# First panel in two halves ahead of X, eight columns of the vectors ahead of X, and matmuls of zeros while TensorE waits

## The edit

SyncE's first loads come in another order: the first half of panel 0 (blocks k = 0 to 3, 256 KB), the eight columns of the vectors that hold `g_attn` (4 KB), X's first part, the second half of panel 0, the rest of X, panel 1, the early constants, panel 2, the other 362 columns of the vectors, panel 3. ScalarE and VectorE split panel 0 by halves, the first ahead of X's first block, or of its `h_lo`, the second after the second block. TensorE begins panel 0 with its first half and waits for the second ahead of k = 4. From the moment the tile `p_cmp[0]` is cleared, TensorE multiplies it by itself fourteen times (128 x 128 floats, float32, into a bank that nothing reads at that time). Two uses of semaphores are merged, so that counts shift by 16.

```diff
@@ -460,14 +460,18 @@
 
     @block.sync
     def _(sp):
-        sp.dma_start(vec[:], a["vectors"]).then_inc(in_v, 16)
         for n, (f, g) in enumerate(X_PARTS):
+            if n == 0:
+                sp.dma_start(raw[:, 0, 0:4, :], a["panels"][0][:, 0:4, :]).then_inc(sem("first_half_landed"), 16)
+                sp.dma_start(vec[:, 0:KT], a["vectors"][:, 0:KT]).then_inc(in_x[0], 16)
             sp.dma_start(X[:, f:g, :], a["x"][:, f:g, :]).then_inc(in_x[n], 16)
             if n == 0:
-                sp.dma_start(raw[:, 0], a["panels"][0]).then_inc(landed[0], 16)
+                sp.dma_start(raw[:, 0, 4:8, :], a["panels"][0][:, 4:8, :]).then_inc(landed[0], 16)
+        sp.dma_start(raw[:, 1], a["panels"][1]).then_inc(landed[1], 16)
         sp.dma_start(cst[:, 0:C_EARLY], a["consts"][:, 0:C_EARLY]).then_inc(in_c, 16)
-        for u in range(1, RING):
-            sp.dma_start(raw[:, u], a["panels"][u]).then_inc(landed[u], 16)
+        sp.dma_start(raw[:, 2], a["panels"][2]).then_inc(landed[2], 16)
+        sp.dma_start(vec[:, KT:V_ALL], a["vectors"][:, KT:V_ALL]).then_inc(in_v, 16)
+        sp.dma_start(raw[:, 3], a["panels"][3]).then_inc(landed[3], 16)
         if total > RING:
             with sp.Fori(1, total // RING) as i:
                 for u in range(RING):
@@ -490,8 +494,8 @@
 
 
         gp.wait_ge(sem("rel_rows"), 2)
-        gp.dma_start(scratch_t, r8[:]).then_inc(sem("rel_placed"), 16)
-        gp.wait_ge(sem("rel_placed"), 16)
+        gp.dma_start(scratch_t, r8[:]).then_inc(sem("rows_stored"), 16)
+        gp.wait_ge(sem("rows_stored"), 16)
         for n in range(8):
             gp.wait_ge(used, done(AT["q3"] + n))
             gp.dma_start(scratch_r[:, n * REL_ROWS:(n + 1) * REL_ROWS, :],
@@ -533,7 +537,7 @@
         fox_keys(0)
         gp.dma_start(w2k[:], a["w2k"]).then_inc(sem("w2_loaded"), 16)
         gp.dma_start(w2v[:], a["w2v"]).then_inc(sem("w2_loaded"), 16)
-        gp.wait_ge(sem("rows_stored"), 16)
+        gp.wait_ge(sem("rows_stored"), 32)
         bias_rows(0)
         bias_rows(1)
         for n in range(2):
@@ -591,7 +595,7 @@
         for h in range(H2):
             gp.wait_ge(sem("o_factor"), h + 1)
             gp.dma_start(scratch_f[h], factor[:, h % 2, :]).then_inc(sem("rows_stored"), 16)
-            gp.wait_ge(sem("rows_stored"), 16 * (h + 2))
+            gp.wait_ge(sem("rows_stored"), 16 * (h + 3))
             gp.wait_ge(sem("factor_loaded"), 16 * h) if h else None
             gp.wait_ge(sem("o_normed"), h - 1) if h >= 2 else None
             src = bass.AP(tensor=scratch_f.tensor, offset=h * T, ap=[[0, P], [1, T]])
@@ -697,12 +701,14 @@
 
         act.wait_ge(setup, 1)
         act.activation(row_max[:, 0, 0:1], p_cmp[0][:, 0, 0:1], ACT.Copy)
-        act.wait_ge(in_v, 16)
+        act.wait_ge(sem("first_half_landed"), 16)
+        act.activation(w_hi[:, 0, 0:4, :], raw[:, 0, 0:4, :], ACT.Copy)
         for f in range(KT):
-            act.wait_ge(in_x[X_PART_OF[f]], 16)
+            act.wait_ge(in_x[X_PART_OF[f]], 16 if f else 32)
             act.activation(h_hi[:, f, :], X[:, f, :], ACT.Copy, scale=vcol("g_attn", f)).then_inc(n_hi, 1)
-            if f == 0:
-                first_hi(0)
+            if f == 1:
+                act.wait_ge(landed[0], 16)
+                act.activation(w_hi[:, 0, 4:8, :], raw[:, 0, 4:8, :], ACT.Copy).then_inc(hi_ready, 1)
         first_hi(1)
         for f in range(KT):
             act.wait_ge(n_acc, f - 1) if f > 1 else None
@@ -711,6 +717,7 @@
                 first_hi(2)
         first_hi(3)
         act.wait_ge(in_c, 16)
+        act.wait_ge(in_v, 16)
         act.activation(row_max[:, 0, 0:1], eps, ACT.Sqrt)
         act.wait_ge(n_sum, 1)
         act.activation(rs1[:], ps[:, 4, :], ACT.Sqrt, scale=1.0 / D, bias=eps).then_inc(n_rms, 1)
@@ -1193,13 +1200,17 @@
         for b in range(3):
             dve.memset(p_cmp[b][:], 0.0)
         dve.memset(blk_f[:].rearrange("p j (g c) -> p (j g) c", c=CW)[:, :, NCB:CW], 0.0).then_inc(setup, 1)
-        dve.wait_ge(in_v, 16)
+        dve.wait_ge(in_x[0], 32)
         for f in range(KT):
             dve.wait_ge(n_hi, f + 1)
+            if f == 0:
+                dve.tensor_tensor(w_lo[:, 0, 0:4, :], raw[:, 0, 0:4, :], w_hi[:, 0, 0:4, :].bitcast(F32), ALU.subtract)
             dve.scalar_tensor_tensor(h_lo[:, f, :], X[:, f, :], vcol("g_attn", f), h_hi[:, f, :].bitcast(F32),
                                      ALU.mult, ALU.subtract).then_inc(n_lo, 1)
-            if f == 0:
-                panel_lo(0)
+            if f == 1:
+                dve.wait_ge(hi_ready, 1)
+                dve.tensor_tensor(w_lo[:, 0, 4:8, :], raw[:, 0, 4:8, :], w_hi[:, 0, 4:8, :].bitcast(F32), ALU.subtract)\
+                   .then_inc(lo_ready, 1)
         panel_lo(1)
         for f in range(KT):
             dve.wait_ge(n_sq, f + 1)
@@ -1211,6 +1222,7 @@
             if f == 3:
                 panel_lo(2)
         panel_lo(3)
+        dve.wait_ge(in_v, 16)
         dve.wait_ge(n_rms, 1)
         chain(dve.reciprocal(rs1[:], rs1[:]))
 
@@ -1798,7 +1810,7 @@
                 return
             h = w // 2
             dve.wait_ge(sem("exp2_done"), 2 * (w + 1))
-            dve.wait_ge(sem("rows_stored"), 16 * h) if h >= 2 else None
+            dve.wait_ge(sem("rows_stored"), 16 * (h + 1)) if h >= 2 else None
             dve.reciprocal(factor[:, h % 2, :], row_sum[:, h % 2, :]).then_inc(sem("o_factor"), 1)
 
         def by_token(t):
@@ -2071,10 +2083,12 @@
 
         def project(n, out, ready=False, inside=None):
 
-            pe.wait_ge(lo_ready, n + 1)
+            pe.wait_ge(lo_ready, n + 1) if n else None
             for k in range(KT):
                 if ready:
                     pe.wait_ge(n_lo, k + 1)
+                if n == 0 and k == 4:
+                    pe.wait_ge(lo_ready, 1)
                 hi, lo = w_hi[:, n % RING, k, :], w_lo[:, n % RING, k, :]
                 pe.matmul(out, hi, h_hi[:, k, :], start=k == 0, stop=False, skip_group_check=True)
                 pe.matmul(out, hi, h_lo[:, k, :], start=False, stop=False, skip_group_check=True)
@@ -2140,6 +2154,10 @@
                                 start=True, stop=True)
             ins.then_inc(sem("cmp_folded"), 1)
 
+        pe.wait_ge(setup, 1)
+        zeros = p_cmp[0][:].rearrange("p t c -> p (t c)")
+        for n in range(14):
+            pe.matmul(ps[:, 7, 0:P], zeros, zeros, start=True, stop=True)
         for n, name in enumerate(PROJ[:NONE]):
             if name[0] == "c":
                 compress(n)
```

## The program it belongs to

```python
def first_block(x, ...):
    h = rms_norm(x, g_attn[l])          # x: 1 x 512 x 1024
    z = h @ w_in[l]                     # split into q, k, v, gates of both branches
    ...
    o_fox = fox_attention(...)
    o_nsa = nsa_attention(...)
    merged = sigmoid(g_a) * (o_fox @ w_br_fox[l]) + sigmoid(g_b) * (o_nsa @ w_br_nsa[l])
    x = x + merged @ w_out[l]
    h = rms_norm(x, g_mlp[l])
    x = x + square(relu(h @ w_ff1[l])) @ w_ff2[l]
    return rms_norm(x, g_final)
```

## Where the time went without the edit

| | |
|---|---|
| time, median of 3 runs | 1702.37 us (1701.43 to 1702.43) |
| profiled execution, its own time | 1701.97 us |
| its span | 1700.2 us |
| TensorE busy | 1620.6 us, 95% of the span |
| VectorE busy | 1110.1 us, 65% |
| ScalarE busy | 715.8 us, 42% |
| chain that ended last | TensorE 77%, VectorE 13%, ScalarE 5% |

### Profiler output for the unedited kernel

One profiled execution on the slowest core, in us unless ns is written; L12 is line 12 of the kernel. 1 busy time (PEld: TensorE's weight loads), 2 busy tenths in 40 slices (PEclk: granted clock), 3 DMA queues, 4 the chain that ended last, 5 costly groups with the idle time before them and its releaser, 6 DMA issues.

```text
span 1700.2 us, 21980 instructions
## 1 busy us (share of the span) xinstructions
PE 1620.6 (95%) x7956; PEld 1337.8 (79%) x7956; DVE 1110.1 (65%) x1700; ACT 715.8 (42%) x1232; POOL 164.8 (10%) x188
## 2 busy tenths in 40 slices
PE   7999989998999999999989999998999899999997
PEld 5887777767788888888867778887779788888886
DVE  6666787875666666753676579998666644444356
ACT  5436866664443232322443244455533432232232
POOL 0121200000300000000003960000000000000000
PEclk9999999998999999999999999999999999999998
DMA  4456511112635555532313222122333233333233
GB/s 161 163 177 176 128 38 51 56 52 64 245 98 201 208 173 209 174 123 63 99 56 118 87 63 62 63 47 54 104 107 93 73 95 99 99 99 94 92 100 98
DMA packets 50002, 185.45 MB, mean 109 GB/s; under 512 B 6953, under 2 KB 9257, under 8 KB 47489
## 3 DMA queue, kind: packets, MB, share of 16 engines
q1 hardware_dynamic: 39600, 136.76, 25.4%
q0 software_dynamic: 10320, 47.62, 8.9%
HBM read 174.85 MB, written 6.87 MB: 107 GB/s over the span
## 4 chain that ended last, share of the span: by engine, by line
PE 77%; DVE 13%; ACT 5%; issue 3%; DMA 1%; SPq 0%; ACTq 0%; DVEq 0%
PE ps L2017 17%; PE ps L2018 16%; PE ps L2019 16%; PE ps L2079 2%; PE ps L2081 2%; PE ps L2080 2%; PE ps L2261 1%; PE ps L2427 1%; PE ps L2428 1%; PE ps L2429 1%; PE ps L2263 1%; PE ps L2262 1%; ACT w_hi L681 1%; DVE w_lo L1187 1%; PE ps L2222 1%
## 5 line engine op out<-in xcount | busy, mean ns | idle before, releaser
L2017 PE MATMUL ps<-h_hi,w_hi 128*128 128x512 f32 x832 | 329.6, 396 | 9.8 <-DVE h_lo L1685 3.7
L2019 PE MATMUL ps<-h_hi,w_lo 128*128 128x512 f32 x832 | 324.4, 390 | 0.0
L2018 PE MATMUL ps<-h_lo,w_hi 128*128 128x512 f32 x832 | 324.3, 390 | 0.0
L1187 DVE TENSOR_TENSOR w_lo<-raw,w_hi 128x1024 fp32r<-128x1024 f32 x181 | 228.0, 1262 | 110.4 <-ACT w_hi L681 84.6
L614 ACT ACTIVATE w_hi<-raw 128x1024 fp32r<-128x1024 f32 x125 | 131.4, 1052 | 168.1 <-DMA raw<-in_panels 168.0
L2017 PEld LDWEIGHTS ps<-h_hi,w_hi 128*128 128x128 f32 x832 | 156.3, 188 | 50.1 <-DVE h_lo L1685 5.8
L2018 PEld LDWEIGHTS ps<-h_lo,w_hi 128*128 128x128 f32 x832 | 156.3, 188 | 33.3 <-issue 1.9
L2019 PEld LDWEIGHTS ps<-h_hi,w_lo 128*128 128x128 f32 x832 | 156.3, 188 | 32.6
L2017 PE MATMUL ps<-f_hi,w_hi 128*128 128x512 f32 x408 | 164.9, 404 | 0.0
L2018 PE MATMUL ps<-f_lo,w_hi 128*128 128x512 f32 x408 | 159.4, 391 | 0.0
L2019 PE MATMUL ps<-f_hi,w_lo 128*128 128x512 f32 x408 | 159.2, 390 | 0.0
(11 more groups left out here) (422 smaller groups left out, 3312.3 us busy)
## 6 DMA issues: line engine op xcount, KB each, us to landing
raw<-in_panels SPq DMA_DIRECT2D x252, 512.0 KB, 3.5
wm<-in_w_mod POOLq DMA_DIRECT2D x16, 1536.0 KB, 8.4
scratch_r<-scratch_t POOLq DMA_DIRECT2D x8, 320.0 KB, 5.1
kd<-k_hi POOLq DMA_DIRECT2D x16, 128.0 KB, 2.6
kd<-k_lo POOLq DMA_DIRECT2D x16, 128.0 KB, 3.8
bias<-scratch_c POOLq DMA_DIRECT2D x8, 256.0 KB, 3.6
bias<-scratch_r POOLq DMA_DIRECT2D x8, 256.0 KB, 2.9
X<-in_x POOLq DMA_DIRECT2D x1, 2048.0 KB, 9.7
```

The source lines that it names most:

```text
L1187: dve.tensor_tensor(w_lo[:, n % RING], raw[:, n % RING], w_hi[:, n % RING].bitcast(F32), ALU.subtract)\
L2017: pe.matmul(out, w_hi[:, u, b, :], hi[:, k, :N], start=start, stop=False)
L2018: pe.matmul(out, w_hi[:, u, b, :], lo[:, k, :N], start=False, stop=False)
L2019: ins = pe.matmul(out, w_lo[:, u, b, :], hi[:, k, :N], start=False, stop=stop)
```

## On the chip

The edit hardly moved the run time (-0.25%).

The changed kernel takes 1696.89 us (median of 8 runs, 1695.68 to 1698.42), the kernel before 1701.1 us (8 runs, 1699.61 to 1702.43): a ratio of 0.9975 (95% interval 0.9964 to 0.9986), a gain of 4.2 us where 2.7 us were forecast. The profiled execution has a time of 1698.42 us and a span of 1696.6 us, against 1701.97 and 1700.2 us before.

A forecast was written before the change was run, and what follows sets the result against it. The prediction took the start as bound first by loading, then by TensorE. Panel 1 starting at 16.3 instead of 19.0 us gains 2.7 us, kept to the end: 1699.7 us, between 1697.8 and 1701.7.

The forecast's parts named there:

- the gain at the start, set against 1702.37 us, gives the end within 2 us: Whole kernel: 2.7 us won at panel 1's start stays won to the end, giving 1699.7 us, between 1697.8 and 1701.7.
- The slow stretch should fall on the zeros: TensorE's start: zeros run from about 1.5 us for about 6 us or somewhat more, taking the slow step; then data sets the pace.
- panel 1's remainder: VectorE, ahead of panel 1: remainder takes 1.23 us, is done at 16.2, so panel 1 starts at 16.3 instead of 19.0 us.
- The bound of the gain: Start of panel 1: gain at most about 3.3 us, where panel 1 would follow panel 0 at once.
- The way to the other side: Panel 0: slow step returns in gaps, end past 19 us; short packets delay X by some microseconds; 1706 us, slower 0.07.
- 4 KB instead of 185 KB are worth 0.45 us: Loads ahead of X: fewer vector bytes at about 410 GB/s; ScalarE's last six conversions of X start at 9.9 instead of 10.38.
- The constants' term: Loads ahead of panel 1: 228 KB of constants within 409 KB less, 1.0 us together; panel 1 lands at about 13.8 instead of 14.84.
- Panel 0 in halves starts TensorE earlier, but is not what ends last: Panel 0 on TensorE: halves bring an earlier start but do not set the end; no size given.

## Afterwards

### Why the prediction was wrong in the time and met the start by two errors

**The main cause.** Of the 4.2 us the traces show 2.69 at the place of the change: panel 1 begins at 16.33 us instead of 19.02. The order of the loads brings them. With only that order (eight columns of the vectors first, the constants behind panel 1, panel 0 whole, no zeros) panel 1 began at 15.74, 15.99 and 16.23 us in three executions, as early as with the whole change or earlier. Zeros alone on the old order won 1.46 us there, the zeros on the new order with panel 0 whole a further 1.2 to 1.7 us (14.57 us); in the change itself, with the halves, no gain of the fourteen zeros there was seen (16.07 us without them, with X's first part converted 0.97 us sooner, 16.33 with them). Another 1.2 us are won far behind the change, at 444 to 453 us, where X is loaded a second time: TensorE waited 1.4 us for it before and does not wait now. This goes with the zeros: in the six executions profiled without them (two of the kernel before, three with the order alone, one with order and halves) that load took 9.5 to 9.7 us and TensorE waited 1.1 to 1.4 us, in the five with them it took 8.3 to 8.5 us and the lead over the kernel before grew by 1.2 to 1.4 us there. By the times alone the parts are not shown: the order alone gained 0.9 us and the zeros alone 0.2, both within the scatter, and only versions with both 2.6 to 4.7.

**The step that failed in the time: that the gain at the start, set against 1702.37 us, gives the end within 2 us.** The start was forecast at 16.3 us and measured at 16.33. But the forecast time was taken from the median of three runs, 1702.37 us; eight runs gave 1701.1 and 33 later ones 1701.09. That is 1.3 us of the 2.8 us between 1699.7 and 1696.89. The other 1.5 us are gained behind the start, which the prediction took as unchanged. A mark for the end of the start is the column sum of the squares, a matmul three blocks into panel 2 (26.50 us before, 23.81 us after); the rest is the span less its start. In the two profiles the rest is 1673.7 and 1672.8 us, 0.9 us apart: 1.2 us won at the second load of X, another 1.2 where the mean clock from 385 to 405 us was 0.91 instead of 0.74, 1.1 lost at a fall of the clock from 299.4 to 302.8 us, and 0.4 lost in smaller shifts.

Why the second load of X is faster with the zeros was not tested by itself. Where it was slow, a transfer of 16 KB of program code began 7.1 to 7.3 us after its issue, while it was under way, in all six executions; with the zeros, which put more instructions into TensorE's program ahead of it, that transfer had begun before the issue or none fell into it. A gain of this kind is luck: nothing in the change aims at it.

The falls of the clock vary between executions of one kernel: with the order alone the rest was 1676.0, 1672.1 and 1673.1 us at mean clocks of 0.990, 0.992 and 0.992, and 3.6 of the 3.9 us between the first two arose in two stretches where the first one's clock was low for longer (0.87 against 0.94 from 350 to 403 us, 0.97 against 1.00 from 850 to 900 us). So one execution can differ by more than the gain in question. The spans of 33 runs of the kernel before go the same way: at a clock of 0.992 ten lie between 1698.0 and 1700.3 us, at 0.989 and below seven between 1700.7 and 1702.2.

**What stays open.** Start and second load of X together would give the change 3.9 us, and 4.2 were timed; with 24 zeros 4.3 of 4.6, with zeros and panel 0 whole 4.7 of 5.6. Elsewhere the sum does not come out: the zeros alone are timed 0.2 us faster where 2.9 would be due, the version with zeros, panel 0 whole and the constants ahead of panel 1 2.6 of 5.2, the order alone 0.9 of some 3 (though beside one another single executions of it took 1697.41 and 1698.54 us and of the kernel before 1700.52 and 1701.89), the order with halves and no zeros 0.6 of 2.95. In the first three the mean clock of the timed runs was lower (medians 0.990, 0.989 and 0.991 against 0.992 before), so falls of the clock took a part; for the last it was 0.992 too. Why the clock falls more often in some versions, and what the last one lost, was not shown. The merged semaphores act at 45 to 85 us and from 1027 to 1183 us, away from both places named above.

**"The slow stretch should fall on the zeros" failed.** They brought TensorE to the fast step at 5.8 us, but ended at 6.97, and after 2.16 us without work the clock was at 0.50 from 9.2 to 12.6 us, under the first eight real matmuls. With 24 zeros instead of 14 there was no idle time and no fall, and panel 1 began 0.65 us earlier, when its data was ready. So the forecast 16.3 us was met by another limit than the one named: not by panel 1's remainder, ready at 15.66 instead of 16.2, but by panel 0 in the slow step. Two errors offset each other, and that is luck. The bound of the gain, 3.3 us at the start, was too low as well: with panel 0 whole and the zeros panel 1 began 4.45 us earlier, at 14.57. The way to the other side that the prediction named, a fall of the clock in the gaps and X held up by the short packets of the eight columns, came half true: the clock did fall, at a cost of 0.65 us, but with panel 0 whole X's first part was converted at 4.46 us, against 5.28 and 4.63 in two executions before.

**"4 KB instead of 185 KB are worth 0.45 us" was too small.** The term priced 181 KB at 410 GB/s. With the new order and panel 0 whole, panel 0's conversion began at 6.10 instead of 8.46 us and the last six conversions of X at 8.38 instead of 10.38, 2.0 us and more; with the halves, the latter at 9.51, 0.87 us. ScalarE's conversion of panel 0 before:

```profile
8.46 1.06 ACT L696 ACTIVATE w_hi<-raw 128x1024 fp32r<-128x1024 f32 x1 [2.46 <-DMA raw<-in_panels]
```

The rate of the first microseconds explains a part: from 4 to 6 us the kernel before moved 248 GB/s, at which 181 KB would be 0.75 us. The bytes show more: by 8.46 us the kernel before had moved 1.89 MB (223 GB/s on the mean), by 6.10 us the one with panel 0 whole 1.13 MB (186 GB/s). So 0.75 MB less had passed when panel 0 was there, four times the 181 KB; before, more of the later loads moved ahead of panel 0's end. Why was not shown. The constants' term stood closer: behind panel 1 they let it begin 0.53 us earlier, where 228 KB at 410 GB/s are 0.57.

**"Panel 0 in halves starts TensorE earlier, but is not what ends last" failed in its first half.** The order starts it earlier, not the halves: with them the first real matmul came at 9.13 us, with the panel whole at 8.47, and X's first part was converted at 6.89 instead of 4.46 us. Panel 1 began 1.76 us later with the halves, of which 0.65 us go with the fall of the clock: with 24 zeros and no fall it was 1.11 us. By time the two can't be told apart (1696.89 and 1696.35 us).

### What to carry to other kernels

Look at the first transfers in a queue: a table of which 4 KB are needed at once should not stand whole ahead of the first operands, and its bytes over the later rate did not price it (0.45 us forecast, 2.0 us and more measured). Filling work for TensorE has to reach up to the data, as an idle time behind it can cost the fast clock again (2.16 us did, 1.94 us did not). For a gain of a few microseconds in 1,700, take a mark in the trace behind the change and judge start and rest apart, with several executions of each; then follow the lead over the kernel before along one engine's instructions, as a jump far from the change (1.2 us at 444 to 453 us here) need not be the work of the idea that was tried.

### What the runs showed of the hardware

- Idle times of 2.16 and 3.13 us on TensorE were followed by the slow step, ones of 1.94 and 0.78 us were not. In the kernel with only the new order the first real matmul came at 8.56 to 8.66 us in three executions, yet panel 1 began at 15.74, 15.99 and 16.23 us: seven, eight and nine matmuls ran wholly in the slow step, and the start of panel 1 shifts by 0.5 us. The Trainium skill, "TensorE: Matmul & The Clock Gate", Part 1 (The HAM clock gate), says that one kernel can show 6, 11 or 14 slow matmuls at its start. By that rule the start of panel 1 would shift from execution to execution, and the three traces agree, by 0.5 us.
- Matmuls of zeros, 128x128 in float32, brought TensorE to the fast step and held it there: with 24 of them the real matmuls that had their data stood 0.23 us apart from panel 0's second on.
- The same loads landed at different times: X's first part was converted at 6.89, 6.55 and 5.92 us in three kernels with the same loads (14, 24 and no zeros), one execution each.
- In one unchanged kernel a further 3.4 us at the low clock cost 1.45 us in one stretch and a further 6.8 us cost 2.2 us in another; over eleven executions the time at the low clock between 30 and 1680 us was 13.7 to 27.3 us.
- A load of 2 MB landed 9.5 to 9.7 us after its issue in six executions in which a 16 KB transfer of program code (about 0.96 us) began 7.1 to 7.3 us after that issue, and after 8.3 to 8.5 us in five in which none did.
